# Attention constants loaded under the input projection, and the output projection fused with the expert queries

## The chip, the cores and the metric

The kernel runs on one core of one Trainium2 chip, in one launch. The metric is the device time in microseconds. All tensors are fp32 in HBM; the large products run in fp32r.

## The reference

One layer of a hybrid decoder over 512 prompt tokens and 8 x 8 sample tokens (D = 2048), 576 tokens in all:

```
xn = rms_norm(x, g_attn);  gq, gk, gv, gr, ga, sq, sk, sv = split(xn @ w_in)
o_gla = gated linear attention (4 heads, chunks of 64; samples: a recurrence on state_gla)
o_swa = attention over a window of 128 with sinks (16 heads, 2 key heads, rope)
h   = x + concat(gla_output(o_gla, gr), o_swa) @ w_out
hn  = rms_norm(h, g_ffn)
q   = hn @ w_q;  top 16 of each half of the keys, top 16 of their sums: 128 experts a token
out = h + sum over the experts of gate * gelu(hn . u_e) * v_e ;  final rms_norm
```

## The kernel before

The program is a row of stages, each a block in which the five engines have a program of their own, kept in order by semaphores. At the end of a stage all engines meet. SyncE (SP) issues most transfers.

Every large product is made of three fp32r passes: a matrix is taken apart into a rounded part ("hi", a copy by ScalarE) and the rest ("lo", a subtraction), and `product` (L103 on) adds hi x hi, hi x lo, lo x hi over 16 chunks of the contraction, 48 matmuls into one bank. The activations are held as `c.act[HI]` and `c.act[LO]`, 128 x 16 x 576.

The stages, in order: `norm_transpose` (first norm), `project` (14 slices of w_in, in two slots; 5 tiles of tokens each, the fifth that of the samples with a second form of product that reads `pair`, two halves that GpSimd copies at the stage's start, L286), `attend` for the prompt (4 turns of 128 tokens), `attend` for the samples, `merge_heads`, `expert_queries`, `route`, `experts`, `finish`.

In `attend`, ScalarE first issues the loads of 9 constants (triangles, masks, the gate's weights and so on; 9 for the samples too, L871) and waits for all; TensorE (PE) and VectorE (DVE) wait for them too, before their first work. The projection's parts are loaded meanwhile by SyncE; GpSimd (POOL) rotates queries and keys (L815). In the samples' stage VectorE and GpSimd first add the low halves of the samples' projection to the high ones (L631).

`merge_heads` has 16 steps, one for each 128 columns of w_out. A step loads a slice of 1 MB and the 288 KB of x that it is added to (L390, L392), rounds it on ScalarE (L402), subtracts on GpSimd (L430), and makes two products of 288 tokens. VectorE adds x (L457), ScalarE squares the sum (L410) and stores it to HBM (L412), GpSimd adds the squares (L438). Behind the last step comes the norm for all 576 tokens: PE's sum over partitions (L501), VectorE's scaling (L466), ScalarE's root (L419), reciprocal (L469), 16 scalings (L480), rounding (L422) and subtraction (L473, L447). The first slice of the queries' weights is loaded and split beside it.

`expert_queries` has 8 steps in the same manner, with two slots that hold a whole slice for both halves of the tokens (L1355, L1365, L1374, L1385).

`route` begins with three loads of constants, loads of the first rows of the experts' table u, and the scores of the first tile of tokens (L1787); then PE makes the dot products of row after row (L1807), of which ScalarE makes gelu (L1558), with the scores of later tiles between. The search of the best keys is VectorE's. `u` rows are rounded by ScalarE (L1551) and split by GpSimd (L1607).

Of the kernel before, what the change touches and what calls it, by code (L numbers as in the profile page):

```python
# [5 lines left out]
ALU = mybir.AluOpType  # L6
ACT = mybir.ActivationFunctionType
AX_X = mybir.AxisListType.X
F32 = mybir.dt.float32
# [232 lines left out]
def project(nc, c, name, weights, first, dst):  # L242
# [5 lines left out]
    with ctx:  # L248
        slices, cols = weights.shape[0], weights.shape[3]
        raw = [first[0], sb(name + "_raw", [P, KC, cols])]  # L250
# [7 lines left out]
        paired = sem(name + "_paired")  # L258
# [3 lines left out]
        def _(sp):  # L262
# [6 lines left out]
            in_pairs(sp, slices, load)  # L269

# [51 lines left out]
        def _(pe):  # L322
            pe.wait_ge(paired, 2)
# [14 lines left out]
            def products(n, s, more):  # L338
                pe.wait_ge(split, n + 2)
                for t in range(TILES):  # L340
# [4 lines left out]
                    else:  # L345
                        last = sample_product(s)
# [5 lines left out]
def merge_heads(nc, c, next_weights, first):  # L352

    ctx, sb, sem = stage(nc)
    with ctx:
        raw = sb("mh_raw", [P, 2, KC, P])  # L360
        w = [sb("mh" + part, [P, 2, KC, P], F32R) for part in ("_hi", "_lo")]
        h_t = sb("mh_h_t", [P, KC, TOKENS])
        normed_here = sb("mh_normed", [P, 2, 4, TOKENS])
        square = sb("mh_square", [P, 2, TOKENS])
        squares = normed_here[:, 0, 0, :]
        scale = square[:, 0, :]
        ones = normed_here[:, 1, 0, 0:P]
        here, h_stored = [[sem(f"mh_{x}{s}") for s in range(2)] for x in ("here", "h_stored")]
        rounded, split, summed, moved = sem("mh_rounded"), sem("mh_split"), sem("mh_summed"), sem("mh_moved")
        squared, tallied, cleared, whole = sem("mh_squared"), sem("mh_tallied"), sem("mh_cleared"), sem("mh_whole")  # L370
        meaned, rooted, inverted, scaled = sem("mh_meaned"), sem("mh_rooted"), sem("mh_inverted"), sem("mh_scaled")
        hi_ready, lo_ready, lo_too = sem("mh_hi_ready"), sem("mh_lo_ready"), sem("mh_lo_too")
        block = ctx.enter_context(nc.Block())
        first_here, first_rounded, first_split = (sem("mh_first_" + s) for s in ("here", "rounded", "split"))
        first_raw, first_hi, first_lo = first
        parts = KC // 4


        in_raw = raw[:, :, :, :].rearrange("p s k n -> p (s k n)")[:, 0:4 * TOKENS].rearrange("p (k t) -> p k t", k=4)
        normed = [normed_here[:, 0], normed_here[:, 1], in_raw, normed_here[:, 0]]  # L380

        def part(k):
            return slice(None), slice(4 * k, 4 * k + 4), slice(None)
# [14 lines left out]
        def _(act):  # L398
# [5 lines left out]
            def step(n, s, more):  # L404
                if more:
                    hi(n + 1, 1 - s)
# [1982 lines left out]
```

## Time and profile before

| | |
|---|---|
| three runs | 3995.05, 3999.44, 3999.47 us; median 3999.44 us |
| the profiled execution | 3998.05 us, span 3996.1 us |
| busy in the span | PE 92%, DVE 61%, POOL 49%, ACT 31% |
| mean granted clock of TensorE | 0.948 of full speed |

Stages by the trace: first norm to 53.6 us, input projection to 510, prompt attention to 773, sample attention to 911, output projection to 1131, its norm to 1166, queries to 1271, routing with the dots of all rows to some 2150, experts to 3952, final norm to 3996. All times are from the span's start.

A timeline row has start, duration, engine, line, operation, tiles (out<-in), shapes, count, and in brackets the idle time before it with what ended it. The granted clock is 1.00 at TensorE's higher level, 2.4 GHz, and 0.50 at its lower, 1.2 GHz.

### The profile page before, as it was taken

The page shows a single profiled execution, that of the slowest core. Times are in us where ns is not written, and L with a number is a line of the kernel's source. Part 1 is how long each engine was busy: PE and PEld are TensorE (multiplying, and loading weights), DVE is VectorE, ACT ScalarE, POOL GpSimd, SP SyncE. Part 2 cuts the span into 40 slices and gives each one's busy share as a digit, 9 for nine tenths or more (in the row PEclk, how much of TensorE's full clock was granted, in tenths as well). Part 3 has the DMA queues.
Part 4 walks back from the last instruction along what each step waited for, and adds up shares of the span by engine and source line. Part 5 has one row for each costly group of instructions (what it writes and reads, how often), then busy time and mean ns, then how long its engine had stood idle before and what let it go on. Part 6 is the DMA issues. An engine that isn't in the chain of part 4 may idle for free. (4 is left out here: it accounts for less than half of the span.)

```text
span 3996.1 us, 68032 instructions
## 1 busy us (share of the span) xinstructions
PE 3679.9 (92%) x26136; PEld 3597.9 (90%) x26136; DVE 2435.8 (61%) x3102; ACT 1222.5 (31%) x1291; POOL 1938.9 (49%) x1206
## 2 busy tenths in 40 slices
PE   6999957578969999999999999999999999999995
PEld 6999945358968999999999999999999999999995
DVE  5222146440032999444445888888887888888886
ACT  3111024311222444444443333233333233333322
POOL 1110133203433999988872554554454555554451
PEclk8999967668989999999999999999999999999997
DMA  4233011223312656555557888888888888888877
GB/s 164 105 115 111 25 63 39 54 85 123 142 51 94 204 198 210 201 204 204 206 198 285 308 304 313 305 312 309 315 308 294 310 319 308 306 313 302 321 287 247
DMA packets 256491, 855.49 MB, mean 214 GB/s; under 512 B 27104, under 2 KB 109792, under 8 KB 183106
## 3 DMA queue, kind: packets, MB, share of 16 engines
q1 hardware_dynamic: 183982, 546.08, 38.9%
q0 software_dynamic: 48928, 283.39, 18.4%
q10 hardware_dynamic: 23476, 24.61, 1.8%
q8 instruction: 67, 1.10, 0.1%
q14 instruction: 38, 0.31, 0.0%
HBM read 788.62 MB, written 65.31 MB: 214 GB/s over the span
## 5 line engine op out<-in xcount | busy, mean ns | idle before, releaser
L1939 POOL DMA_INDIRECT fetched<-in_v,at x256 | 526.6, 2057 | 653.0 <-DVE total L2056 593.5
L2124 PE MATMUL bank<-coef_hi,act_hi 128*128 128x320 f32 x2048 | 634.8, 310 | 13.0 <-DVE coef_lo L2043 8.3
L2056 DVE SCALAR_TENSOR_TENSOR total<-fetched,coef_s,total 128x2048 f32<-128x2048 f32 x256 | 600.6, 2346 | 71.8 <-issue 59.5
L2124 PE MATMUL bank<-coef_hi,act_lo 128*128 128x320 f32 x2048 | 633.1, 309 | 0.0
L2124 PE MATMUL bank<-coef_lo,act_hi 128*128 128x320 f32 x2048 | 633.1, 309 | 0.0
L1943 POOL DMA_INDIRECT hot_s<-hot_scratch,at x256 | 381.2, 1489 | 241.2 <-DVE coef_s L2049 164.3
L2124 PEld LDWEIGHTS bank<-coef_hi,act_hi 128*128 128x128 f32 x2048 | 385.3, 188 | 14.2 <-issue 5.8
L1991 ACT ACTIVATE hot<-bank 128x320 f32<-128x320 f32 x128 | 55.9, 437 | 1115.4 <-PE bank L108 1105.1
L108 PE MATMUL bank<-act_hi,first_hi 128*128 128x320 f32 (+1 forms) x1152 | 354.8, 308 | 34.7 <-DVEq L1389 30.3
L2124 PEld LDWEIGHTS bank<-coef_lo,act_hi 128*128 128x128 f32 x2048 | 385.4, 188 | 0.0
L1616 POOL TENSOR_SCALAR rt_first<-rt_number,picks_t 128x128 f32<-128x128 f32 x320 | 353.0, 1116 | 66.3 <-PE bank L1822 66.1
L2124 PEld LDWEIGHTS bank<-coef_hi,act_lo 128*128 128x128 f32 x2048 | 385.1, 188 | 0.0
L2032 DVE TENSOR_TENSOR act_lo<-raw_v,act_hi 128x2048 fp32r<-128x2048 f32 x128 | 293.3, 2292 | 132.9 <-ACT act_hi L1987 132.9
L108 PE MATMUL bank<-act_lo,first_hi 128*128 128x320 f32 (+1 forms) x1152 | 354.5, 308 | 0.0
L108 PE MATMUL bank<-act_hi,first_lo 128*128 128x320 f32 (+1 forms) x1152 | 354.2, 307 | 0.0
L108 PE MATMUL bank<-act_lo,other_hi 128*128 128x320 f32 (+1 forms) x1152 | 353.0, 306 | 0.0
L108 PE MATMUL bank<-act_hi,other_hi 128*128 128x320 f32 (+1 forms) x1152 | 352.9, 306 | 0.0
L108 PE MATMUL bank<-act_hi,other_lo 128*128 128x320 f32 (+1 forms) x1152 | 352.8, 306 | 0.0
L1807 PE MATMUL bank<-act_hi,first_hi 128*128 128x256 f32 x1024 | 290.6, 284 | 7.0 <-POOL first_lo L1607 4.6
L1807 PE MATMUL bank<-act_hi,other_hi 128*128 128x256 f32 x1024 | 287.9, 281 | 0.1
L1807 PE MATMUL bank<-act_hi,first_lo 128*128 128x256 f32 x1024 | 287.0, 280 | 0.0
L1807 PE MATMUL bank<-act_lo,first_hi 128*128 128x256 f32 x1024 | 287.0, 280 | 0.0
(407 smaller groups left out, 9595.5 us busy)
## 6 DMA issues: line engine op xcount, KB each, us to landing
raw_v<-in_v SPq DMA_DIRECT2D x128, 1024.0 KB, 7.1
first_raw<-in_u_t SPq DMA_DIRECT2D x107, 1024.0 KB, 5.0
other_raw<-in_u_t SPq DMA_DIRECT2D x106, 1024.0 KB, 5.3
rt_raw<-in_u_t SPq DMA_DIRECT2D x43, 1024.0 KB, 5.0
gates_scratch<-rt_space SPq DMA_DIRECT2D x5, 4096.0 KB, 12.2
gates<-gates_scratch SPq DMA_DIRECT2D x64, 320.0 KB, 7.6
proj_raw<-in_w_in SPq DMA_DIRECT2D x7, 2496.0 KB, 9.5
mh_raw<-in_w_out SPq DMA_DIRECT2D x16, 1024.0 KB, 4.9
```

The costliest lines, as they stand in the source:

```text
L108: last = pe.matmul(out, stationary(a, k), moving(b, k), start=(k == 0 and n == 0), stop=(k == KC - 1 and n == len(PASSES) - 1))
L1616: last = pool.tensor_scalar(first[:, n % 2, t, :], number[:, :], c.picks_t[:, 0, at:at + 1], c.picks_t[:, 2, at:at + 1], ALU.is_equal, ALU ...
L1807: last = pe.matmul(c.bank[:, 5 + s, 0:SPARSE], u[a][s][:, k, :], c.act[b][:, k, 0:SPARSE], start=(k == 0 and n == 0), stop=(k == KC - 1 an ...
L1939: pool.indirect_dma_start(fetched[:, k % 2, :], None, c.d.v, bass.IndirectOffsetOnAxis(ap=at[:, s, k:k + 1], axis=0)).then_inc(fetched_her ...
L1943: pool.indirect_dma_start(hot_s[:, k:k + 1], None, row_elements, bass.IndirectOffsetOnAxis(ap=at[:, s, FETCH + k:FETCH + k + 1], axis=0)). ...
L1991: act.activation(hot[:, r, :], c.bank[:, r % 2, 0:DENSE], ACT.Gelu).then_inc(hot_ready, 1)
L2032: dve.tensor_tensor(v_slot(LO, s), raw_v[:, s].rearrange("e r (a d) -> e (r a) d", d=SPARSE), v_slot(HI, s).bitcast(F32), ALU.subtract).th ...
L2056: dve.scalar_tensor_tensor(out=total[:, :], in0=fetched[:, k % 2, :], scalar=coef_s[:, k:k + 1], in1=total[:, :], op0=ALU.mult, op1=ALU.ad ...
L2124: last = pe.matmul(c.bank[:, 4 + m, 0:DENSE], v_chunk(a, q % 2, r, m), coef[z][:, r, :], start=(r == 0 and n == 0), stop=(r == ROWS - 1 an ...
```

## The change

1. Constants: `attention_constants` places all constants of both attention stages in `c.space`, which before is the second raw buffer of the projection (`c.space` is allocated ahead of it). SyncE loads them at the end of its program in `project`, once the last slice is split, and waits for them there. `attend` reads them there and has no loads, no wait for them; five temporaries lie in the same space too, and `k2`, `k2_old` lie in the buffers of the rotation.
2. `project`: PE waits for the two halves of `pair` at the fifth tile of a slice, not at the start.
3. `merge_and_query` takes the place of `merge_heads` and `expert_queries`. It is written out in 48 steps without loops: 16 steps of w_out for the first 288 tokens, 16 for the second, 8 of the queries for the first, 8 for the second. Each step has its own slice of 1 MB (so each slice is loaded and split twice) in one of two slots; the subtraction is VectorE's. x comes in four pieces behind the first four slices. The norm of a half is done behind its 16 steps: the sum, scaling, root and reciprocal in steps 16 and 32, and one of four groups of 4 x 288 columns in each of the four steps behind. h is stored by GpSimd.
4. Rows 0 and 1 of u are loaded, rounded and split as steps 48 and 49 of the same row; `route` starts with the dot products of row 0, then the first scores, and loads from row 2 on.

```diff
@@ project
+            sp.wait_ge(split, slices + 1)
+            for at, src in c.consts:
+                sp.dma_start(at, src).then_inc(consts_here, 16)
+            sp.wait_ge(consts_here, 16 * len(c.consts))
...
-            pe.wait_ge(paired, 2)
...
+                        pe.wait_ge(paired, 2)
                         last = sample_product(s)
@@ merge_and_query, sync
+            for t in range(chunks):
+                if t >= 2:
+                    sp.wait_ge(split, t - 1)
...
+                sp.dma_start(raw[t % 2][:, :, :], src).then_inc(raw_here[t % 2], 16)
+                if t < 4:
+                    sp.dma_start(h_t[:, group(t), :], c.d.x_t[:, group(t), :]).then_inc(x_here[t], 16)
@@ gpsimd
+            for t, (half, n) in enumerate(merges):
+                pool.wait_ge(squared, t + 1)
+                if t:
+                    pool.wait_ge(tallied, t)
+                pool.tensor_tensor(squares[:, columns(half)], squares[:, columns(half)], square[:, t % 2, :], ALU.add).then_inc(tallied, 1)
+                if half == 1:
+                    pool.dma_start(c.d.h_t[:, n, :], h_t[:, n, :]).then_inc(h_stored, 16)
@@ scalar
+            def hi(t):
+                act.wait_ge(raw_here[t % 2], 16 * (t // 2 + 1))
+                if t >= 2:
+                    act.wait_ge(summed, t - 1)
+                act.activation(w[HI][t % 2][:, :, :], raw[t % 2][:, :, :], ACT.Copy).then_inc(rounded, 1)
+
+            hi(0)
+            for t in range(steps):
+                if t + 1 < chunks:
+                    hi(t + 1)
+                if t < len(merges):
+                    half, n = merges[t]
+                    act.wait_ge(moved, t + 1)
+                    if t >= 2:
+                        act.wait_ge(tallied, t - 1)
+                    act.activation(square[:, t % 2, :], h_t[:, n, columns(half)], ACT.Square).then_inc(squared, 1)
+                if t in (KC, 2 * KC):
+                    half = t // KC - 1
+                    act.wait_ge(meaned, half + 1)
+                    act.activation(scale[:, columns(half)], scale[:, columns(half)], ACT.Sqrt).then_inc(rooted, 1)
+                if t in group_of:
+                    half, g = group_of[t]
+                    act.wait_ge(scaled, 4 * half + g + 1)
+                    act.activation(c.act[HI][:, group(g), columns(half)], normed[:, g % 2], ACT.Copy).then_inc(hi_ready, 1)
+            hi(chunks - 1)
@@ vector
+            lo(0)
+            for t in range(steps):
+                if t + 1 < chunks:
+                    lo(t + 1)
+                dve.wait_ge(summed, t + 1)
...
+                    dve.tensor_tensor(h_t[:, n, columns(half)], bank, h_t[:, n, columns(half)], ALU.add).then_inc(moved, 1)
...
+                    dve.reciprocal(scale[:, columns(half)], scale[:, columns(half)]).then_inc(inverted, 1)
...
+                if t - 1 in group_of:
+                    act_lo(*group_of[t - 1])
+                if t in group_of:
...
+                    for j in range(4):
...
+                        last = dve.scalar_tensor_tensor(out=normed[:, g % 2, j, :], in0=h_t[:, n, columns(half)], scalar=c.g_ffn[:, n:n + 1],
+                                                        in1=scale[:, columns(half)], op0=ALU.mult, op1=ALU.mult)
+            lo(chunks - 1)
@@ tensor
+            for t in range(steps):
...
+                pe.wait_ge(split, t + 1)
+                if t >= 4:
+                    pe.wait_ge(moved, t - 3)
+                if t >= len(merges):
+                    pe.wait_ge(lo_ready, 4 * (half + 1))
+                product(pe, c.bank[:, t % 4, 0:HALF], lambda part, k: w[part][t % 2][:, k, :],
+                        lambda part, k: c.act[part][:, k, columns(half)]).then_inc(summed, 1)
+                if t in (KC, 2 * KC):
...
+                    pe.matmul(c.bank[:, 4 + done, 0:HALF], ones[:, :], squares[:, columns(done)], start=True, stop=True).then_inc(whole, 1)
@@ attend, scalar
-            for dst, src in consts:
-                act.dma_start(dst[:], src).then_inc(const_here, 16)
-            act.wait_ge(const_here, all_consts)
@@ route, tensor
+            rows(0, 1, row)
             scores(0)
-            rows(0, EARLY_ROWS, row)
+            rows(1, EARLY_ROWS, row)
```

## Rows read from the trace of the kernel before

**Rows 1.** The page's busy times; the table of stages (us; busy us by engine, granted clock).

```profile
PE 3679.9 (92%) x26136; PEld 3597.9 (90%) x26136; DVE 2435.8 (61%) x3102; ACT 1222.5 (31%) x1291; POOL 1938.9 (49%) x1206
...
1131.00:1166.00 35.00, 2.26 (x4) 1.18 (x4) 28.60 (x22) 12.94 (x8) 11.03 (x3) 0.53 0.02 8
```

**Rows 2.** Timeline at the start of the input projection.

```profile
53.60 1.04 POOL L286 CAST proj_pair<-act_hi 128x1024 fp32r<-128x1024 f32 x1 [6.17 <-POOLq L73]
...
56.11 0.62 PE L108 MATMUL bank<-slice_hi,act_hi 128*128 128x312 f32 x1 [9.43 <-POOL proj_pair L286]
```

**Rows 3.** Timeline at the start of the prompt's attention.

```profile
526.56 1.38 POOL L815 TENSOR_TENSOR prompt_rt<-prompt_cur,prompt_trig 128x576 f32<-128x576 f32 x1 [6.05 <-DMA prompt_trig<-in_trig]
...
535.84 1.97 PE L1227 MATMUL bank<-ident,prompt_roped 128*128 128x128 f32 x8 [0.95 <-POOL prompt_roped L815]
```

**Rows 4.** Timeline at the samples' start; transfers by queue, 772 to 792 us.

```profile
788.98 2.28 DVE L631 TENSOR_TENSOR sample_cur<-sample_cur,sample_state 64x2048 f32<-64x2048 f32 x1 [9.21 <-DMA sample_state<-gates_scratch]
...
789.20 0.26 PE L1155 MATMUL bank<-ident,sample_cur 64*16 64x64 f32 x1 [23.97 <-DMA sample_own<-in_own]
...
q10 hardware_dynamic: 850, 0.29, 9.8%
```

**Rows 5.** Timeline at the start of the output projection.

```profile
917.61 1.91 ACT L402 ACTIVATE mh_hi<-mh_raw 128x2048 fp32r<-128x2048 f32 x1 [8.53 <-DMA mh_h_t<-in_x_t]
...
919.67 4.50 POOL L430 TENSOR_TENSOR mh_lo<-mh_raw,mh_hi 128x2048 fp32r<-128x2048 f32 x1 [35.45 <-ACT mh_hi L402]
...
924.30 0.60 PE L108 MATMUL bank<-act_hi,mh_hi 128*128 128x288 f32 x1 [15.94 <-POOL mh_lo L430]
```

**Rows 6.** Timeline of plain steps; the page's transfers (KB, us to landing).

```profile
939.43 0.46 DVE L457 TENSOR_TENSOR mh_h_t<-bank,mh_h_t 128x288 f32 x1 [5.93 <-PE bank L108]
...
1105.10 0.46 DVE L457 TENSOR_TENSOR mh_h_t<-bank,mh_h_t 128x288 f32 x1 [5.94 <-PE bank L108]
...
1105.77 0.69 ACT L410 ACTIVATE mh_square<-mh_h_t 128x576 f32 x1 [10.12 <-DVE mh_h_t L457]
...
mh_raw<-in_w_out SPq DMA_DIRECT2D x16, 1024.0 KB, 4.9
...
fi_h<-h_t_scratch SPq DMA_DIRECT2D x3, 1024.0 KB, 13.8
```

**Rows 7.** Timeline of the norm behind the output projection.

```profile
1133.53 2.26 PE L501 MATMUL bank<-mh_normed 128*128 128x288 f32 x4 [3.18 <-POOL mh_normed L438]
...
1137.03 3.75 DVE L469 RECIPROCAL mh_square<-mh_square 128x576 f32<-128x576 f32 x1 [0.75 <-ACT mh_square L419]
...
1140.82 5.92 DVE L480 SCALAR_TENSOR_TENSOR mh_normed<-mh_h_t,g_ffn,mh_square 128x576 f32<-128x576 f32 x8
...
1143.86 2.12 ACT L422 ACTIVATE act_hi<-mh_normed 128x2304 fp32r<-128x2304 f32 x1 [6.86 <-DVE mh_normed L480]
...
1146.66 2.55 DVE L473 TENSOR_TENSOR act_lo<-mh_normed,act_hi 128x2304 fp32r<-128x2304 f32 x1
...
1148.97 5.13 POOL L447 TENSOR_TENSOR act_lo<-mh_normed,act_hi 128x2304 fp32r<-128x2304 f32 x1 [10.82 <-ACT act_hi L422]
...
1149.13 7.78 DVE L480 SCALAR_TENSOR_TENSOR mh_raw<-mh_h_t,g_ffn,mh_square 128x576 f32<-128x576 f32 x4
```

**Rows 8.** Timeline of a pause in routing; table of windows behind it, PE alone.

```profile
1684.80 0.38 PE L1807 MATMUL bank<-act_hi,first_hi 128*128 128x256 f32 x1 [2.23 <-DVE first_lo L1759]
...
1686.00:1688.00 2.00, 2.00 (x13) 0.57 0.22 57
```

**Rows 9.** Timeline from the last product of the queries into routing.

```profile
1270.57 0.46 DVE L1385 COPY query_t<-bank 128x288 f32<-128x288 f32 x1 [5.94 <-PE bank L108]
...
1276.15 0.29 DVE L1731 TENSOR_TENSOR rt_own<-ident,rt_number 128x128 f32<-128x128 f32 x1 [5.13 <-DMA rt_number<-in_number]
...
1296.92 0.39 ACT L1558 ACTIVATE rt_hot<-bank 128x256 f32<-128x256 f32 x1 [1.76 <-PE bank L1807]
...
1308.23 0.39 ACT L1558 ACTIVATE rt_hot<-bank 128x256 f32<-128x256 f32 x1 [1.76 <-PE bank L1807]
```

More of the change, by code:

```diff
@@ L349, in _, with merge_and_query @@
             in_pairs(pe, slices, products)
-def merge_heads(nc, c, next_weights, first):
+def merge_and_query(nc, c, slots):
     ctx, sb, sem = stage(nc)
     with ctx:
[L360 to L372, printed above, removed]
-        block = ctx.enter_context(nc.Block())
[L374 to L383, printed above, removed]
@@ L385, in _, with columns, group @@
+        queries = [(half, h) for half in range(2) for h in range(PHEADS)]
+        steps = len(merges) + len(queries)
+        chunks = steps + FIRST_ROWS
+        group_of = {KC * (half + 1) + 1 + g: (half, g) for half in range(2) for g in range(4)}
+        def columns(half):
+            return slice(half * HALF, (half + 1) * HALF)
+        def group(g):
+            return slice(4 * g, 4 * g + 4)
         @block.sync
         def _(sp):
-            def load(n, s, more):
-                sp.wait_ge(split, n + 1)
-                sp.sem_inc(c.held, 1)
-                sp.dma_start(raw[:, s], c.d.w_out[bass.ds(n, 1)].rearrange("a p k n -> (a p) k n")).then_inc(here[s], 16)
-                sp.sem_inc(c.held, 1)
-                sp.dma_start(h_t[:, bass.ds(n, 1), :], c.d.x_t[:, bass.ds(n, 1), :]).then_inc(here[s], 16)
@@ L449, in _ @@
+            hi(chunks - 1)
         @block.vector
         def _(dve):
-            def step(n, s, more):
-                dve.wait_ge(here[s], n * 16 + 16 * (2 - s))
-                for half in range(2):
-                    dve.wait_ge(summed, n * 2 + (4 + half + 1))
-                    dve.sem_inc(c.held, 1)
-                    columns = h_t[:, bass.ds(n, 1), half * HALF:(half + 1) * HALF]
-                    dve.tensor_tensor(columns, c.bank[:, 2 * s + half, 0:HALF].unsqueeze(1), columns, ALU.add).then_inc(moved, 1)
@@ L485, in _, with lo, act_lo @@
-            lo(parts - 1)
+            def lo(t):
+                dve.wait_ge(rounded, t + 1)
+                dve.tensor_tensor(w[LO][t % 2][:, :, :], raw[t % 2][:, :, :], w[HI][t % 2][:, :, :].bitcast(F32), ALU.subtract).then_inc(split, 1)
+            def act_lo(half, g):
+                dve.wait_ge(hi_ready, 4 * half + g + 1)
+                at = slice(None), group(g), columns(half)
+                dve.tensor_tensor(c.act[LO][at], normed[:, g % 2], c.act[HI][at].bitcast(F32), ALU.subtract).then_inc(lo_ready, 1)
@@ L654, in tokens @@
             return bass.ds(i * P, P) if prompt else slice(SEQ, TOKENS)
[L656 to L661 removed]
+        if not prompt:
             ck, cv = c.d.cache_k, c.d.cache_v
[L664 removed]
         if prompt:
@@ L1523, in _ @@
             sp.dma_start(number[:, :], c.d.number).then_inc(const_here, 16)
-            for m in range(3):
-                load(0, m, m)
+            load(0, FIRST_ROWS, FIRST_ROWS)
             rows(0, LATE, row)
```

266 lines of the change are left out of this document (87 added, 179 removed).

## The prediction

> **What bounds the kernel now.** I read the busy times first. TensorE (PE) is busy 92% of the span, so the question is what happens in the remaining gaps [rows 1]. A table of stages shows them. The largest is the 35 us behind the output projection, in which the second RMS norm runs: they hold 2.26 us of matmuls, at half clock [rows 1]. Then I read each gap's rows for what ended it. At the start of the input projection PE waits for two GpSimd copies [rows 2]. At both attention starts it waits for a constant, 24.0 us in the samples' stage by the waits [rows 4] and as long in the prompt's; here the reader must ask what was late besides it. Before the output projection's first product it waits 15.9 us for a weight slice: load, ScalarE rounding, GpSimd subtraction [rows 5]. The chain that ended last lies in the final stage and says nothing on these places. Everything behind the routing's start is untouched; I take any time won before it at full value, because PE is the full engine there.
>
> **Projection start.** PE no longer waits for the two copies, only its fifth tile does, 30 us later. The copies run from 53.60, PE from 56.11 [rows 2]: 2.4 us gone. The low clock at the start is paid in both kernels. Bounds 0 and 2.5; I take 2.4.
>
> **Prompt constants.** Nine loads leave ScalarE's queue, and SyncE issues all constants of both stages under the last two slices, where nothing waits for it: hidden. But PE's wait is not won. PE's next work after the gate product needs the rotated queries, and it still waited 0.95 us for GpSimd's rotation then; the rotation had started at 526.56 upon its table's transfer [rows 3]. What is left is that this transfer meets less traffic: between 0 and 2 us; I take 1.0, the half.
>
> **Sample constants.** The same. The last parts of the projection land just before 788.98, where VectorE adds them, and in VectorE's order this add stands ahead of the copy of the gate input that PE's transpose feeds. The constant landed 0.2 us later [rows 4]. So only less traffic counts: ScalarE's queue had 9.8% of the engines' time in these 20 us [rows 4], 2.0 us; I take 1.9, bounds 0 and 2.5.
>
> **First product of the fused stage.** The rounding no longer waits for the columns of x (about 0.7 us of transfer, an estimate from their size beside the slice's, 288 to 1024 KB), and VectorE subtracts in about 2.3 us (2.55 us for 2304 columns [rows 7], scaled to 2048) instead of GpSimd's 4.5 [rows 5]. Gain 2.9; bounds 2.2 and 3.4.
>
> **A plain step of the fused stage.** Products, columns and passes stay: 48 of 48 matmuls. VectorE's additions at 939.43 and 1105.10 are 26 products apart, 6.37 us each [rows 6]. Every product now has its own slice, loaded twice over the stage, in two slots. After product t ends, these follow in line before product t+2 may start: addition 0.46 and 0.21 to ScalarE [rows 6], square of 288 columns about 0.42 (0.69 for 576), rounding 1.91 [rows 5], subtraction 2.3, handovers 0.3. That is 5.7 us, under the 6.37 of product t+1: hidden, with 0.7 to spare. If it were longer, each step would pay. The load has 8.3 us (two steps of 12.74 less rounding, subtraction, handovers); the median is 4.9 [rows 6].
>
> **The norm inside the stage.** It is what is traded: 35.8 us of idle PE and 2.3 us of low clock at the restart (first product 8.7 instead of 6.4) go. In their place, at steps 16 and 32, comes the tail of a half: an own sum by PE (two of the four records of 2.26 us at the low clock, about 0.6 at the high one), scaling, root, half the 3.75 us reciprocal, which almost fit: stall 1.0 and 0.6 with PE's own. At the four steps behind each, the queues stand in one ring: VectorE addition 0.5, subtraction of the last group 1.35 (1152 columns), four scalings at 0.45, 1.85 in all (eight of double width took 5.92), ScalarE's rounding of the group 1.16 (2.12 for 2304), rounding of the slice 1.96, VectorE's subtraction 2.3, handovers 0.3 [rows 5 to 7]. That is 9.4 us, against 6.37. In the first of the four the subtraction is missing, so 1.7 are lost, then 3.0 three times: 10.7 us, with the tail's 0.6 11.3 for the second half. In the first half GpSimd's addition of squares also falls into these steps. [Rows 7] show what it does: a VectorE scaling with two SBUF inputs started at 1149.13 under a GpSimd addition of 5.13 us, and the four took 7.78 us, where eight had taken 5.92. So each of its four steps takes 0.7 us more (the addition of 288 columns, a seventh of that one), and the first half loses 11.3 + 0.4 + 2.8 = 14.5 us. PE's clock will fall in these pauses: after 2.2 us of idleness PE was at 0.57 of full clock two us later [rows 8]. As PE isn't the last in the ring there, it costs only at the end, 1 us each. In all 14.5 + 11.3 + 2 = 28 us lost.
>
> The Trainium skill (SBUF — State Buffer, Who interferes with whom) says that a VectorE instruction with two SBUF inputs contends with a GpSimd instruction that reads SBUF; the rows agree, 5.6 us of waiting for one. It speaks against this change, which moves the slices' subtraction to VectorE and leaves the squares on GpSimd. By the rule they collide only in the norm's steps, as in a plain step GpSimd adds while VectorE waits for ScalarE. The page ScalarE: Activation LUTs (What ACT_TABLE_LOAD costs) puts a switch of tables at 2.66 us with its drain; the sum would lose 1.4 us more by it at step 16.
>
> Sum for the stage: before, PE ran and paused from 924.30 to 1270.4: 346.1 us. After: 48 products of 6.37 (305.9) + 2.3 cold start + 28 = 336.2. Gain 9.9; bounds: 27 less lost (if nothing but PE's own sums shows), giving 37, and 18 more lost (eight steps at the low clock through, 11.6 us instead of 9.4), giving -8.
>
> **The start of routing.** Two rows of the experts' table are loaded, rounded and split in the fused stage. The second one's rounding waits for the last product: 1.91 + 2.3 us come before the stage's end, which is 3.9 us later than now. Then constants as before, 5.6 us after the last copy [rows 9]. PE then runs row 0 at once (6.5 us, low clock at first), scores (about 2.1 us, an estimate for 32 short matmuls at the high clock), row 1, waits about 1 us for row 2's split, which stands behind ScalarE's moves of the scores. ScalarE's records for rows 1 and 3 are 11.31 us apart: 5.65 a row [rows 9]. So row 3 ends 5.1 + 4.5 + 6.5 + 2.1 + 3 x 5.65 + 1 = 36.1 us after the last product; now it is 1308.2 - 1270.4 = 37.8 [rows 9]. Gain 1.7; bounds -3 and 6. VectorE's search of the best keys starts 6.5 us later; it is the full engine there, yet done long before PE needs it.
>
> **Sum.** 2.4 + 1.0 + 1.9 + 2.9 + 9.9 + 1.7 = 19.8 us. The profiled execution took 3998.05 us (span 3996.1); minus 19.8 is 3978.2. The median of the runs is 1.4 above the profiled one: 3979 us.
>
> **Rivals.**
> (A) As worked out: 3979, its own range 3971 to 3987.
> (B) The norm's ring is worse: low clock throughout in the eight steps, as a pause of 2.2 us already brought it down [rows 8], or each scaling waits for GpSimd. Up to 18 us of the gain go: 3987 to 3997. Against it: PE is busy two thirds of such a step.
> (C) The constants were the real gate of the attention stages: PE starts 7 us earlier in the prompt stage, and the samples' wait of 24.0 us is partly won; 8 us more than in A, 3971 or less, with a shorter ring 3962. For it: the two waits, 24 us each. Against it: GpSimd's and VectorE's rows at the same places [rows 3, 4].
> (D) Slower: the doubled loads bind. One slice per 6.37 us in two slots; if a load takes over 8.3 us from issue to landing, every step is longer by half the excess. The kernel's loads of this size took from 4.9 to 13.8 us [rows 6]; with 10.0 it is 0.85 us over 37 plain steps, 31 us: 4010. It decides from a landing of 9.4 us, where the gain of 20 is used up. Against it: only one load is under way at a time after the first steps; the first four bring also the columns of x in 1152 KB pieces, but PE is cold then. The same price would come from any lengthening of the 5.7 us line by 1.5 us.
> (E) It doesn't do what it says: the loads of constants come late under the projection's end. SyncE has nothing behind them; 2 in 100, inside the range.
>
> **How the numbers follow.** A 0.55, B 0.20, C 0.12, D 0.11, E 0.02. 0.2% is 8 us, what a measurement of this kernel can tell from no change: faster means under 3991.4. All of A and C and half of B lie there: 0.77; the other half of B, E and the near end of D within: 0.14; slower 0.09. The range that leaves two in ten out takes A, most of B and the near end of C: 3965 to 3996.
>
> **What would show it.** PE's first product at about 53.7; rotation in the prompt stage at 525.5 rather than 526.56 behind its barrier; no wait for a constant; in the fused stage products 6.37 us apart with no idle PE, and five places of pause after steps 16 and 32, each 1 to 3.7 us, about 24 us in all; row 0 of routing before the scores. Wrong would be: pauses between plain steps (D), over 40 us of pauses in the norm steps (B), a PE start in the prompt stage that pulls ScalarE's first exponential by over 3 us (C), or a routing that starts later than 36 us behind the last product.

## The result, and the profile after

The changed kernel takes 3973.42 us (median of 4 runs, 3971.32 to 3975.72) where the kernel before takes 3998.31 (4 runs): a ratio of 0.9941, 95% interval [0.9929, 0.9954], so 24.9 us faster. The forecast was 3979, 19.8 us faster, and the time lies in its range. The profiled execution took 3971.32 us, span 3969.7.

The page's busy times of the kernel after (engine, us, share, instructions):

```profile
PE 3681.4 (93%) x26136; PEld 3596.4 (91%) x26136; DVE 2548.7 (64%) x3174; ACT 1268.9 (32%) x1334; POOL 1846.2 (47%) x1209
```

PE has the same 26136 matmuls and the same busy time as in [rows 1]; the 26.4 us that the span lost were idle time of PE. VectorE is 113 us busier and GpSimd 93 us less: the slices' subtraction has moved. To see where the idle time went, I read the same events in both traces, stage after stage. First the start of the projection, on PE (start, duration, line, shapes, idle time before it and what ended it):

```profile
54.07 0.62 PE L108 MATMUL bank<-slice_hi,act_hi 128*128 128x312 f32 x1 [7.42 <-DVEq L306]
```

The idle time was 9.43 us and GpSimd's copies ended it [rows 2]; 2.0 us are gone. Next the prompt's start, GpSimd and then PE:

```profile
523.04 1.38 POOL L817 TENSOR_TENSOR prompt_rt<-prompt_cur,prompt_trig 128x576 f32<-128x576 f32 x1 [5.54 <-DMA prompt_trig<-in_trig]
...
532.32 1.97 PE L1222 MATMUL bank<-ident,prompt_roped 128*128 128x128 f32 x8 [8.21 <-POOL prompt_roped L817]
```

Nothing waits for a constant any more, and PE waits 8.21 us for the rotation where it waited 0.95 [rows 3]. The rotation's table ended GpSimd's idle time after 5.54 us instead of 6.05. In the samples' stage the same is seen on VectorE, PE and SyncE's queue:

```profile
784.71 2.28 DVE L642 TENSOR_TENSOR sample_cur<-sample_cur,sample_state 64x2048 f32<-64x2048 f32 x1 [6.56 <-DMA sample_state<-gates_scratch]
...
778.21 0.27 PE L1150 MATMUL bank<-ident,sample_cur 64*16 64x64 f32 x1 [14.24 <-DVE sample_cur L642]
...
787.50 0.40 SPq L765 DMA_DIRECT2D sample_state<-in_state_in  x1
```

PE starts 11 us earlier than in [rows 4] and then waits; the addition of the parts is 4.3 us earlier. SyncE's first load of the stage stands at 773.20 us before and at 771.94 after, so 3.0 of these were won within the stage. The start of the fused stage, ScalarE, VectorE, PE:

```profile
911.72 1.91 ACT L419 ACTIVATE first_hi<-first_raw 128x2048 fp32r<-128x2048 f32 x1 [6.84 <-DMA first_raw<-in_w_out]
...
913.66 2.29 DVE L445 TENSOR_TENSOR first_lo<-first_raw,first_hi 128x2048 fp32r<-128x2048 f32 x1 [5.94 <-ACT first_hi L419]
...
916.10 0.58 PE L108 MATMUL bank<-act_hi,first_hi 128*128 128x288 f32 x1 [11.94 <-DVE first_lo L445]
```

The subtraction of 4.50 us became one of 2.29, and PE's idle time 11.94 instead of 15.94 [rows 5]. Inside the stage, one whole step behind step 32, first VectorE and then ScalarE:

```profile
1153.62 0.45 DVE L466 COPY query_t<-bank 128x288 f32<-128x288 f32 x1
1153.99 1.35 DVE L450 TENSOR_TENSOR act_lo<-mq_normed,act_hi 128x1152 fp32r<-128x1152 f32 x1
1155.25 1.80 DVE L483 SCALAR_TENSOR_TENSOR mq_normed<-mq_h_t,g_ffn,mq_scale 128x288 f32<-128x288 f32 x4
1160.09 2.29 DVE L445 TENSOR_TENSOR first_lo<-first_raw,first_hi 128x2048 fp32r<-128x2048 f32 x1 [3.04 <-ACT first_hi L419]
1162.30 0.45 DVE L466 COPY query_t<-bank 128x288 f32<-128x288 f32 x1
...
1157.08 1.17 ACT L438 ACTIVATE act_hi<-mq_normed 128x1152 fp32r<-128x1152 f32 x1 [5.71 <-DVE mq_normed L483]
1158.15 1.90 ACT L419 ACTIVATE first_hi<-first_raw 128x2048 fp32r<-128x2048 f32 x1
```

This is the ring of the prediction: every row starts when the one before it ends, from a copy out of PSUM to the next, 8.68 us later, and PE isn't in it. The same step behind step 16, where GpSimd also adds squares (VectorE, then GpSimd):

```profile
1041.30 1.35 DVE L450 TENSOR_TENSOR act_lo<-mq_normed,act_hi 128x1152 fp32r<-128x1152 f32 x1
1042.57 2.35 DVE L483 SCALAR_TENSOR_TENSOR mq_normed<-mq_h_t,g_ffn,mq_scale 128x288 f32<-128x288 f32 x4
...
1041.95 1.36 POOL L408 TENSOR_TENSOR mq_squares<-mq_squares,mq_square 128x288 f32<-128x288 f32 x1 [6.50 <-ACT mq_square L430]
```

Four scalings take 2.35 us instead of 1.80, and three steps in a row are 9.22 us long. The distances between VectorE's copies out of PSUM give the whole stage: 15 steps of 6.32; then 6.40, 6.92, 7.95, 9.22, 9.22, 9.21, 6.85; nine of 6.39 to 6.41 and, at step 32, 6.34; then 6.83, 7.42, 8.68, 8.67, 8.68, 8.32, 6.35; then 6.40 to the end. Last the routing's start (VectorE, PE, ScalarE's reads of rows 0 and 3):

```profile
1245.52 0.46 DVE L466 COPY query_t<-bank 128x288 f32<-128x288 f32 x1 [2.10 <-PE bank L108]
...
1255.21 0.55 PE L1733 MATMUL bank<-act_hi,first_hi 128*128 128x256 f32 x1 [9.73 <-PEq L1755]
...
1269.84 0.38 ACT L1485 ACTIVATE rt_hot<-bank 128x256 f32<-128x256 f32 x1
...
1282.82 0.39 ACT L1485 ACTIVATE rt_hot<-bank 128x256 f32<-128x256 f32 x1 [1.76 <-PE bank L1733]
```

From the first product (916.10) to the last copy (1245.52) there are 329.42 us where there were 346.27 [rows 5, 9]. From there to the read of row 3 there are 37.3 where there were 37.7 [rows 9].

### The profile page after: what moved, and what is told of

It reads as the page before. It is cut to its first block and busy times, and to the rows that moved or that the text cites. A ratio compares the mean times of both kernels' runs of the same rounds, so it can differ in the third digit from the quotient of the medians.

```text
span 3969.7 us, 67705 instructions
## 1 busy us (share of the span) xinstructions
PE 3681.4 (93%) x26136; PEld 3596.4 (91%) x26136; DVE 2548.7 (64%) x3174; ACT 1268.9 (32%) x1334; POOL 1846.2 (47%) x1209
## 3 DMA queue, kind: packets, MB, share of 16 engines
q0 software_dynamic: 50208, 288.11, 18.6%
## 5 line engine op out<-in xcount | busy, mean ns | idle before, releaser
L1870 POOL DMA_INDIRECT hot_s<-hot_scratch,at x256 | 411.0, 1605 | 241.2 <-DVE coef_s L1976 164.8
L108 PE MATMUL bank<-act_hi,first_hi 128*128 128x320 f32 (+1 forms) x1408 | 432.8, 307 | 25.8 <-DVE first_lo L445 21.4
L108 PE MATMUL bank<-act_hi,other_hi 128*128 128x320 f32 (+1 forms) x1408 | 428.9, 305 | 4.1 <-DVE other_lo L445 4.1
L108 PE MATMUL bank<-act_lo,first_hi 128*128 128x320 f32 (+1 forms) x1408 | 431.9, 307 | 0.0
L108 PE MATMUL bank<-act_hi,first_lo 128*128 128x320 f32 (+1 forms) x1408 | 431.7, 307 | 0.0
L108 PE MATMUL bank<-act_lo,other_hi 128*128 128x320 f32 (+1 forms) x1408 | 428.2, 304 | 0.0
L108 PE MATMUL bank<-act_hi,other_lo 128*128 128x320 f32 (+1 forms) x1408 | 428.1, 304 | 0.0
L1733 PE MATMUL bank<-act_hi,first_hi 128*128 128x256 f32 x1024 | 290.3, 284 | 12.6 <-PEq L1755 9.7
L108 PEld LDWEIGHTS bank<-act_hi,first_hi 128*128 128x128 f32 x1408 | 267.6, 190 | 27.3 <-issue 12.0
```

Source lines behind the costliest of these rows:

```text
L108: last = pe.matmul(out, stationary(a, k), moving(b, k), start=(k == 0 and n == 0), stop=(k == KC - 1 and n == len(PASSES) - 1))
L1733: last = pe.matmul(c.bank[:, 5 + s, 0:SPARSE], u[a][s][:, k, :], c.act[b][:, k, 0:SPARSE], start=(k == 0 and n == 0), stop=(k == KC - 1 an ...
L1870: pool.indirect_dma_start(hot_s[:, k:k + 1], None, row_elements, bass.IndirectOffsetOnAxis(ap=at[:, s, FETCH + k:FETCH + k + 1], axis=0)). ...
```

## The experiments

All stage lengths below are distances between the same events: P, the projection's last copy out of PSUM; S, SyncE's first load of the samples' stage; L, its load of the old state; O, ScalarE's last rounding of the attention's output; F, the fused stage's first product; Q, the last copy of the queries; R, ScalarE's read of row 3. One profiled execution can differ from another of the same kernel, so I give every trace that bears on a distance. The kernels that were run once took, in us: e1 3994.53, e2 3973.74, e11 3973.19, e3 3957.13, e4 3973.44, e7 3970.46, e8 4047.06, e12 3999.54.

**e1, the moved wait alone.** Kernel before, with

```
-            pe.wait_ge(paired, 2)
             pe.sem_inc(summed, 2 * TILES)
...
+                        pe.wait_ge(paired, 2)
                         last = sample_product(s)
```

> The kernel before, with one edit: the wait for the samples' block stands ahead of the fifth tile's product and no longer ahead of the first. Theory: this wait alone is the projection's 3 us. The first product starts at about 53.7 us, the projection's last copy out of PSUM at 505.8 instead of 508.8, and all later stages keep their lengths: span 3993. Rival: 2.4 us are the wait and the rest comes from another edit of the changed kernel; then the last copy stands at 506.4.

and **e12, the kernel before once more**, run last for the spread.

> The kernel before once more, unchanged, for the spread of its stages between executions. Theory: the projection's last copy stands 1.5 to 2.5 us behind the mean of the nine kernels with the moved wait (506.8 us, between 505.8 and 507.8), at 508.3 to 509.3, so that the wait is worth some 2 us and not the 3.0 of one pair of traces. Rival: 3.0 is right, and it stands at 509.8.

PE's first product of the projection in e1 and in e12, one row of each:

```profile
55.28 0.62 PE L108 MATMUL bank<-slice_hi,act_hi 128*128 128x312 f32 x1 [7.43 <-DVEq L302]
```

```profile
57.05 0.62 PE L108 MATMUL bank<-slice_hi,act_hi 128*128 128x312 f32 x1 [9.43 <-POOL proj_pair L286]
```

P stood at 506.85 in e1, 1 us behind what I expected, and at 509.60 in e12, between the theory and the rival. The stage ahead of the projection is what varies: PE's idle time began (start of the product less its idle time) at 46.68 and 47.62 in the two traces of before, at 46.65, 47.85 and 47.60 in the changed kernel, e1 and e2. Counted from there, P comes after 462.1 and 462.0 us with the old wait. With the new one it comes after 459.0 to 459.5 us in seven traces (the changed kernel, e1, e2, e5, e7, e9, e11) and after 460.4 to 460.5 in the five others (e3, e4, e6, e8, e10), though all twelve have the same edit here. PE's idle time is 1.7 to 2.0 us shorter in all of them. The rest is the clock. In the first 4 us of products the granted clock was 0.50 in both traces of before and in the five, and 0.50 to 0.63 in the seven (0.59 in the changed kernel, 0.63 in e1). In the next 4 us it was 0.82 and 0.86 in before, 0.72 to 0.82 in the five, and 0.98 to 1.00 in the seven. 0.50 is the level of 1.2 GHz, 1.00 that of 2.4. So up to P the wait is worth 1.6 us in some executions and 3.0 in others, 2.3 in the mean of the twelve: the doubt in e12's expectation was right, although P itself stood near the rival's number. The prediction had said that the low clock is paid in both kernels; in five traces of twelve it is paid in full. What is won here is also not kept whole, as the next stage shows.

**e2, the constants back in the attention stages**, in ScalarE's queue, PE and VectorE waiting for them.

```
-            for at, src in c.consts:
-                sp.dma_start(at, src).then_inc(consts_here, 16)
...
         def _(act):
+            for _, dst, src in consts:
+                act.dma_start(dst, src).then_inc(const_here, 16)
+            act.wait_ge(const_here, 16 * len(consts))
```

> The changed kernel, with the constants of each attention stage loaded again inside that stage from ScalarE's queue, and waited for there. Theory: a constant that comes early is worth only the traffic that it leaves behind; the two attention stages together, from the projection's last copy to the last rounding of the attention's output (505.77 to 904.28 in the changed kernel), grow by 1.2 us, about half of it in each stage, and PE's first transpose of the prompt stage moves back by some 10 us without moving the end. Rival: the constants gate the stages: then this stretch grows by 8 us or more.

and **e11**, which adds `sp.wait_ge(const_here, 16 * len(consts))` ahead of SyncE's loads of the caches.

> As e2_const_back, and SyncE waits for the constants too ahead of its loads of the caches in the samples' stage, as in the kernel before. Theory: the samples' stage ends a fixed 116.7 us behind SyncE's first load of the old state, and that load waits for the last transfer of the stage's start. From SyncE's first load to it there are 18.1 to 18.6 us in the two kernels with before's attention, 16.9 in e2_const_back and 15.6 in the changed one: 1.3 us are traffic, 1.4 SyncE's wait. This kernel then has 18.1 to 18.6. Rival: the 1.4 us come from elsewhere (the places of the buffers); it has 16.9.

PE in the samples' stage of e2:

```profile
789.35 0.26 PE L1155 MATMUL bank<-ident,sample_cur 64*16 64x64 f32 x1 [23.66 <-DMA space<-in_g_out]
```

The old wait for a constant is there again, PE starts 11 us later than in the changed kernel, and yet S to O is 133.4 us (133.5 in e11) against 132.3 to 132.8 in nine traces with the constants loaded early. The constants' early load is worth 1.0 us in this stage, all of it ahead of L: S to L is 16.9 and 16.7 against 15.6. But the three traces with before's attention have S to O of 135.3, 136.6 and 136.7, another 1.8 to 3.2 us more. Two parts are in this. From S to L there are 18.1 to 18.6 us in all three, 1.2 to 1.9 more than in e2 and e11: this part comes with the same edit and not from the moved loads. From L to O there are 116.7 in before, as in the other kernels, but 118.5 in e1 and e12. As e12 is the same kernel as before, these 1.8 us lie between executions. In e1 and e12 the granted clock from 85 to 105 us behind L was 0.50 and 0.59, in the twelve others 0.64 to 0.67. SyncE's wait does not explain the first part: e11 didn't show the 18.1 to 18.6 that I had put down to it. What is left is the order of the loads, the place of the constants and working buffers in one tensor, and the keys' copies in the rotation's buffers; I haven't tried these apart, and it stays open.

In the prompt's stage the 0.5 us of the earlier rotation (P to ScalarE's first copy of the rotated queries: 29.1 in before and e1, 28.5 to 28.8 in the changed kernels) doesn't reach the end. P to S takes one of two values, whatever the kernel: 264.3 to 264.7 in seven of the fourteen traces (both of before, e3, e4, e6, e8, e10) and 266.2 to 266.8 in the seven others (the changed kernel, e1, e2, e5, e7, e9, e11). Within either, the means of kernels with early and with late constants differ by under 0.2 us. So the prompt's constants are worth nothing that can be seen, and a pair of traces can be 2 us off here.

The seven traces with the long value are the seven in which the projection was 1 us shorter. The 2 us arise at one place. ScalarE's first exponential stands 43.6 to 44.2 us behind P in these seven, and 41.8 to 42.1 us in six of the others (43.4 in e12). PE's products ahead of it begin 39.0 to 39.7 us behind P in all. Windows of PE in before and in the changed kernel, from 39 us behind P on (window, length, busy, granted clock, DMA share, GB/s):

```profile
548.00:552.00 4.00, 2.77 (x12) 1.00 0.00 0
```

```profile
545.00:549.00 4.00, 4.00 (x11) 0.57 0.00 0
```

From 39 to 43 us behind P the granted clock was 1.00 in six of the traces with the short value (0.71 in e12), and 0.57 to 0.64 in all with the long one. So the executions that win 1 us under the projection lose 2 here, and what the wait is worth has to be read at S. From the start of PE's idle time to S there are 726.5 and 726.3 us with the old wait, 725.4 in e1 and 724.9 to 726.2 in the other eleven, 725.4 in the mean: both stages together won 1.0 us.

**e3, no group steps.** The eight groups of scaling, rounding and subtraction are left out, so the queries are computed from the attention's output.

```
-                if t in group_of:
-                    half, g = group_of[t]
-                    act.wait_ge(scaled, 4 * half + g + 1)
-                    act.activation(c.act[HI][:, group(g), columns(half)], normed[:, g % 2], ACT.Copy).then_inc(hi_ready, 1)
...
                 if t in group_of:
-                    half, g = group_of[t]
-                    (the four scalings and act_lo)
+                    dve.sem_inc(lo_ready, 1)
```

> The changed kernel without the eight group steps of the norm: no scaling, no rounding and no subtraction of the normalised activations (the products of the queries take the attention's output in their place). Theory: the five pauses behind steps 16 and 32 are the ring of this work with the slice's rounding and subtraction. From the first product's start to the last copy's start the stage took 329.4 us; without the groups it takes 309 (21.6 us lost, less the 1.0 us that the scale's own steps cost), every step 6.4 us apart. Rival: part of the loss is PE's (its own sums, the low clock) or the loads': then more than 3 us of it stay.

F to Q was 309.5 us, and every step 6.34 to 6.41, but 6.93 and 6.83 at 17 and 18 and 6.83 at 33. The group steps are 19.9 of the 21.6 us lost; about 1.4 belong to the scale and its reciprocal at these three steps, and the loads hold none of it.

**e4, no additions of squares in steps 17 to 21** (left out of the norm's sum), the rest as changed.

```
+                if KC < t < KC + 6:
+                    pool.sem_inc(tallied, 1)
+                else:
                     pool.tensor_tensor(squares[:, columns(half)], ...
```

> The changed kernel, with GpSimd's addition of squares left out in the five steps 17 to 21. Theory: three of the first half's group steps take 9.22 us where the second half's take 8.67, because VectorE's four scalings (2.34 us instead of 1.80) wait for GpSimd's addition; without it the first half's take 8.67 too, 1.6 to 2.2 us gained in all, and nothing else. Rival: the first half's steps are longer for another reason (the additions into h, ScalarE's squares of 0.45 us, which the second half hasn't): then they stay between 9.1 and 9.2.

The group steps behind 16 became 7.41, 8.67, 8.67, 8.67, the second half's values to 0.01 us (7.42, 8.68, 8.67, 8.68). VectorE's wait for GpSimd is 0.54 us a step, as forecast in kind (0.7). This agrees with the Trainium skill (SBUF — State Buffer, Who interferes with whom), by which a VectorE instruction with two SBUF inputs and a GpSimd instruction that reads SBUF contend. But the next step rose from 6.85 to 8.36, and F to Q was 328.8, 0.6 less and not 2. The windows of PE in e4, behind the last group step and one step later (window, length, busy, granted clock, DMA share, GB/s):

```profile
1068.80:1076.20 7.40, 7.40 (x49) 0.84 0.79 298
1076.20:1082.00 5.80, 5.80 (x46) 1.00 0.37 92
```

The product behind the last pause runs partly at the low clock, with no pause left to hide it. The changed kernel has the same in its second half, with steps as long as e4's:

```profile
1180.00:1188.00 8.00, 8.00 (x50) 0.79 0.79 262
```

It is the step of 8.32. In e2 and e11, whose group steps have the same lengths, this step took 6.76 and 6.79 at full clock, and their F to Q is 327.6. So the place of the low clock changes between executions, and one trace of e4 doesn't show that the shorter pauses brought it there. In windows 1050 to 1059 and 1162 to 1171 the clock was 0.81 as well, but there the ring is longer than the slow product.

**e5, another order in the two queues.** ScalarE rounds slice t+2 in step t, ahead of the root and of the group; VectorE scales while ScalarE rounds the slice, then subtracts the slice, then the same step's group.

```
 ScalarE, step t                      VectorE, step t
     square(t)                            add or copy(t)
-    (root, group g)                 +    four scalings of group g
+    hi(t + 2)                       +    lo(t + 2)
+    root                            +    reciprocal
+    rounding of group g             +    act_lo(g)
-    hi(t + 2), next turn            -    act_lo(g - 1), scalings of g
                                     -    lo(t + 2), next turn
```

> The changed kernel, with another order in the queues of ScalarE and VectorE in the fused stage: ScalarE rounds slice t+2 ahead of the root and of the group's rounding; VectorE does the four scalings of a group while ScalarE rounds the slice, then subtracts the slice, then the group of the same step. Theory: the ring of 9.2 and 8.7 us is a matter of order. VectorE's work of such a step is 5.7 us and ScalarE's 3.4, both under PE's 6.4; the steps behind 16 and 32 come down to 6.4, with 0.4 us left in each of four for GpSimd's addition: 18 to 21 us faster than the changed kernel, 3953 to 3956. Rival 1: VectorE is too full (5.7 us and 0.5 of waiting, with GpSimd's addition over 6.4), and half the loss stays: 3963. Rival 2: the low clock makes the loss: it stays.

3956.7 us, 0.7 above what I expected, beside before's 3998.9; ratio 0.9896, interval [0.9879, 0.9912]. VectorE in two group steps of the first half, and ScalarE below:

```profile
1046.62 0.46 DVE L461 TENSOR_TENSOR mq_h_t<-bank,mq_h_t 128x288 f32<-128x288 f32 x1
1047.00 2.35 DVE L476 SCALAR_TENSOR_TENSOR mq_normed<-mq_h_t,g_ffn,mq_scale 128x288 f32<-128x288 f32 x4
1049.40 2.29 DVE L444 TENSOR_TENSOR other_lo<-other_raw,other_hi 128x2048 fp32r<-128x2048 f32 x1
1051.61 1.35 DVE L449 TENSOR_TENSOR act_lo<-mq_normed,act_hi 128x1152 fp32r<-128x1152 f32 x1
1053.02 0.46 DVE L461 TENSOR_TENSOR mq_h_t<-bank,mq_h_t 128x288 f32<-128x288 f32 x1
...
1047.47 1.90 ACT L419 ACTIVATE other_hi<-other_raw 128x2048 fp32r<-128x2048 f32 x1
1049.38 1.17 ACT L438 ACTIVATE act_hi<-mq_normed 128x1152 fp32r<-128x1152 f32 x1
```

The same instructions with the same durations (2.35 us under GpSimd's addition too) fit into 6.40 us. The rounding of the slice no longer waits for the group, and the group's rounding lies beside the slice's subtraction. F to Q is 308.8 us, as short as with no groups at all, and no step shows the low clock.

**e6, the wait for the routing's constants behind row 0.**

```
-            pe.wait_ge(const_here, 48)
             pe.sem_inc(scored, 1)
...
             rows(0, 1, row)
+            pe.wait_ge(const_here, 48)
             scores(0)
```

> The changed kernel, with PE's wait for the routing's constants moved from ahead of row 0 to ahead of the scores. Theory: row 0 needs no constant; PE starts it 4.8 us earlier (idle 4.9 instead of 9.7 us), and the third row's ScalarE read of PSUM stands 3 to 4.8 us earlier: 3969 to 3970. Rival: the third row's split is late anyway (its load is issued behind the constants): PE waits for it, and under 1.5 us is won.

3966.89 us, 2 under what I expected; ratio 0.9921 [0.9905, 0.9938]. The interval overlaps the changed kernel's, so the trace has to tell. PE's first product of routing:

```profile
1251.40 0.55 PE L1733 MATMUL bank<-act_hi,first_hi 128*128 128x256 f32 x1 [5.80 <-PEq L1754]
```

3.9 us of idle time are gone, and Q to R is 33.4 against 37.3: all of it arrives. It is no accident of one trace: with e9 and e10 the late wait has 32.6 to 33.6, and the early one 37.3 to 39.3 in six traces.

**e7, the scores ahead of row 0.**

```
-            rows(0, 1, row)
             scores(0)
-            rows(1, EARLY_ROWS, row)
+            rows(0, EARLY_ROWS, row)
```

> The changed kernel, with the scores ahead of row 0 again on PE, as in the kernel before. Theory: PE waits for ScalarE's copy of the queries, 1.1 us, before it can start, and the scores run at the low clock (3.8 us in the kernel before); the read of row 3 moves from 37.3 to about 38.5 us behind the last product. Rival: the order is worth nothing, since with the scores first ScalarE's move of them no longer delays the third row's rounding: 37 us.

Q to R was 38.5, the theory's number. But the six traces with the changed order and the changed kernel's wait have 37.3, 37.7, 37.7, 38.1, 38.7 and 39.3 (PE's idle time for the constants alone was 9.7 to 11.3 us; e8, whose rows of u are loaded twice too, is left out). Nothing follows from one run.

**e8, each slice loaded twice,** one load behind the other.

```
+                if t >= 2:
+                    sp.dma_start(raw[t % 2][:, :, :], src).then_inc(again, 16)
+                    sp.wait_ge(again, 16 * (t - 1))
                 sp.dma_start(raw[t % 2][:, :, :], src).then_inc(raw_here[t % 2], 16)
```

> The changed kernel, with each slice of the fused stage from the third on loaded twice, one load behind the other, so that it is there about 9.8 us after the issue of the first. Theory: a slice's load has some 8.5 us; above that each pair of steps takes the load and 4.35 us (rounding, subtraction, handovers), here 14.15 to 14.5 us where 12.79 were, so that plain steps take 7.1 to 7.25 us, and the stage of 329.4 us grows by 26 to 32 us; the group steps of the first half (9.2 us) don't grow. Rival: the margin is smaller or the doubled traffic slows the loads further: over 40 us. Rival 2: the load's place is hidden deeper than I reckon: under 10 us.

4047 us in one run; VectorE's last copy of the queries came 67 us later than in the changed kernel, and the first 15 steps took 8.2 us in the mean, from 6.9 to 10.6. The growth is the first rival's, over 40, and the 7.1 to 7.25 us of the theory were too small, because the loads of the two slots now overlap. SyncE's queue and ScalarE:

```profile
959.40 0.33 SPq L399 DMA_DIRECT2D other_raw<-in_w_out  x1
967.24 0.33 SPq L401 DMA_DIRECT2D other_raw<-in_w_out  x1
...
972.01 1.92 ACT L423 ACTIVATE other_hi<-other_raw 128x2048 fp32r<-128x2048 f32 x1 [3.42 <-DMA other_raw<-in_w_out]
```

The slice is there 12.6 us after its first issue (972.01 less 959.40). By the rule of the expectation a pair of steps takes 12.6 + 4.35 = 16.95 us, 8.5 a step, and here the copies at 967.66 and 984.49 are 16.8 apart. So the margin of the changed kernel is what I took it for: a load may take 12.79 - 4.35 = 8.4 us, and it takes 4.9.

**e9, e5 and e6 in one kernel; e10, with the third row's first half rounded ahead of the scores' move as well** (`u_hi(0, FIRST_ROWS, 0)` one line up, ahead of `scores(0)`).

> The new order of the queues (e5) and the late wait for the constants (e6) in one kernel. Theory: the two gains lie in different stages and add: e5 stood 16.7 us under the changed kernel and e6 6.5 by their medians, 3.9 by the read of the fourth row: 3951 to 3954. Rival: the norm's short stage end brings the routing's start back into the transfers and the sum is under e5's 3956.7 by less than 1.5 us.

> As e9_both, and ScalarE rounds the third row's first half ahead of the scores' move. Theory: PE's wait of 0.6 us for that row's split goes, and the row behind it has its split earlier, 1 to 2 us in all: 3950 to 3953. Rival: the row's load lands behind the scores, so that the scores' move waits for it, VectorE's search starts later, and nothing is won or 1 us lost.

e9: 3948.93 us beside before's 3999.97; ratio 0.9867 [0.985, 0.9883]. F to Q 308.8, Q to R 33.6: both gains are there in full, and the time is 2 us under what I expected. e10: 3948.38, ratio 0.9875 [0.9858, 0.9891]; its Q to R is 32.6, 1 us less, but the times of the two don't differ by what can be measured. Both beat the kernel before by about 51 us, 26 more than the changed kernel does.

## Why the prediction was right, and where its terms were not

The stages by their distances, in us gained; the measured column takes the means over the traces of like kernels:

| term | forecast | measured | from |
|---|---|---|---|
| projection start and prompt constants | 2.4 + 1.0 | 1.0 | start of PE's idle time to S, 726.4 to 725.4 |
| samples' constants | 1.9 | 3.7 | S to O, 136.2 to 132.5 |
| first product | 2.9 | 3.6 | O to F, 15.8, 15.2, 15.3 to 11.7 to 12.0 |
| fused stage | 9.9 | 17.3 | F to Q, 345.9 to 328.6 (327.6 to 329.6) |
| routing start | 1.7 | -0.9 | Q to R, 37.2 to 38.1 |

Their sum is 24.7; the medians are 24.9 apart, with an interval of 18 to 28. Forecast A held: PE is full but in the stage starts, what is won before routing counts, and the norm inside the stage costs a ring. Some luck is in the total: three terms were 7.4, 1.8 and 0.7 us too small and the others 2.4 and 2.6 too large, so that 5 us are left between the sums.

**The fused stage** is the term that was mis-sized most: 28 us lost were forecast, and of the changed kernel's steps 11.2 us behind 16 and 10.4 behind 32 are over 6.37, 21.6 in all. The members of the ring were right, their sum was not. I added durations; but an instruction begins 0.08 to 0.10 us before the record of the one before it on the same engine ends, and the 0.3 us that I added for handovers aren't there: from one engine to another it is 0.03 to 0.04. From start to start the step above is 0.37 + 1.26 + 1.83 + 1.07 + 1.94 + 2.21 = 8.68, and the forecast said 9.4. Over three full steps a half this is 2.2 us each. GpSimd took 0.54 a step for 0.7, and the low clock cost 1.5 us once instead of 1 twice. In [rows 7] the prediction took GpSimd's row of 5.13 us for an addition; it is the subtraction of L447. And of the 5.6 us that one scaling took beside it 0.8 are its own, so that 4.8 were waiting; the 0.7 a step was worked out from these and stands. Plain steps were 6.32 to 6.41 with no idle PE beyond it: the 5.7 us line was hidden, and e8 shows how far it is from showing.

**The ring itself** I took as given once the instructions were there. e5 shows that it isn't: VectorE's work in such a step is 6.3 us (5.6 where GpSimd doesn't add) and ScalarE's 3.4, both under PE's 6.4, and only their order made them wait for each other. In the first half VectorE has 0.1 us to spare, so a little more work there would show.

**The constants.** Rival C is refuted. PE starts 7.8 us earlier in the prompt's stage, counted from P, and 9.7 in the samples', counted from S, and waits for the rotation and for the parts, as the rows of before had it; ScalarE's first exponential, the rival's sign, is not 3 us earlier but where it was (41.8 to 44.2 us behind P, in the traces of before 42.1 and 43.4). But the reason for the samples' gain was only partly right: less traffic gives 1.0 us of the 3.7, some 1.5 lie between S and L in the same edit for a cause that e11 narrowed and didn't find, and the rest, between L and O, is in two of the three traces of before's attention only. For the prompt I counted an earlier rotation as an earlier end; it is earlier, by 0.5, and is lost in the stage.

**Routing.** PE's idle time of 9.7 us was forecast as 9.6. Row 0 and the scores took 9.5 (1255.21 to ScalarE's move at 1264.75) instead of 8.6, and other executions wait up to 1.6 us longer for the constants. That the order was worth something, e7 can't say. The prediction had named a start of routing later than 36 us as a sign of being wrong, and row 3 is read 37.3 us behind the last copy: this term was wrong, a loss of 0.9 for a gain of 1.7. What I passed over is that PE's row 0 has no need of the constants that it waits for, 3.9 us by e6.

**Projection.** The 2.4 us are near the mean up to P, 2.3. What was missed is the clock: it makes this 1.6 or 3.0, and where it gives 1 us more here, it takes 2 from the prompt's stage.

**The last addition.** 3978.2 and 1.4 are 3979.6; the forecast has 3979.

**Rivals B and D.** The table load at step 16 is one record of 1.28 us (from 1027.01) with the root right behind it (1028.31), and step 17 took 6.92 us, 0.09 more than step 33, which has no load. The Trainium skill (ScalarE: Activation LUTs, What ACT_TABLE_LOAD costs) puts a switch at 2.66 us, the load and a drain behind it; here the record of the load ends where the root begins, no drain shows, and the trace decides for 1.3. Rival B's low clock did come inside the ring, and cost nothing there. D was far: 4.9 us of 8.4. Nor did the constants come late (E): SyncE issued them from 451.3 to 460.7 us, 45 us ahead of P.

## What to carry to other kernels

When work is moved into another stage's gaps, add up each engine's busy time per step first: if every engine stays under the bound, a stall is a matter of the order in the queues, and can be taken away. In a ring over in-order queues put the instruction that the bound engine waits for (the next slice's rounding and subtraction) ahead of the one that can be late. A stage's wait for its constants belongs ahead of the first instruction that reads one, not at the stage's head.

A wait that the profile names last need not be the gate: here another input landed within a microsecond of it, so ask what the engine does next. And before a microsecond is credited to an edit, measure it between two events of the same execution, against a second trace of the same kernel, and once more behind the next stage, which may take it back.

## What the runs showed that I had not expected

The prompt's stage takes 264.4 or 266.5 us from P to S, in old and new kernels alike, and nothing between. The long value goes with a low clock from 39 to 43 us behind P and with the short value of the projection; why an execution takes one or the other isn't known. A low clock behind a pause costs only where no pause hides it: e4 took 0.54 us out of each of four group steps and had 1.5 us of low clock in the step behind them, though its second half, e2 and e11 leave open whether the edit did that. e5, e9 and e10, which have no group pauses, ran the stage at full clock from some 5 us behind F. The samples' stage ends 116.5 to 117.1 us behind SyncE's load of the old state in 12 of 14 traces (118.5 in e1 and e12), wherever PE started.
